# Recurrent heads: square before the table load, prefix scans in two runs, a later output norm, and a later state wait

## What was changed

ScalarE squares half 1 of a head that has a successor ahead of the last table load of that head, not behind it. VectorE's eight scans of the next head become two runs of four. The first stays behind the state update of slot 2; the second, with the keys' multiply in front of it, stands behind the scores of slot 3 and ahead of that slot's state update. GpSimd waits for the run that it needs. The norm of half 0 moves from behind slot 5 to behind the scores of slot 6, ahead of that slot's state update. TensorE waits for the carried state at the product that reads it, behind the projection.

```diff
--- before.py
+++ after.py
@@ -761,8 +761,8 @@
                     exponents(par, 3)
                     if nxt:
                         head_tile(h + 1, 2)
-                        pool.wait_ge(g("bb_ready"), hh + 2)
                         for j in range(3):
+                            pool.wait_ge(g("bb_ready"), (hh + 1) * 2 + 1 + j // 2)
                             pool.wait_ge(g("u_ready"), hh * 7 + 2 * j + 2)
                             apart(pool)
                             exponents(1 - par, j)
@@ -773,7 +773,7 @@
 
                 split_in(L * WP_A + 1, 0, i0 + 3)
                 head_tile(0, 3)
-                pool.wait_ge(g("bb_ready"), L * HEADS + 1)
+                pool.wait_ge(g("bb_ready"), L * HEADS * 2 + 2)
                 apart(pool)
                 exponents(0, 0)
                 exponents(0, 1)
@@ -1075,8 +1075,6 @@
                         nc.tensor.matmul(psum[2][:, SC_NEAR:SC_NEAR + P], EX[:, j, EX_KNEAR, t2], EX[:, j, EX_QNEAR, t2], start=True, stop=True)
                         pe.wait_ge(g("ki_ready"), hh * 8 + c + 1)
                         nc.tensor.transpose(psum[3][:, P:2 * P], EX[:, j, EX_END, t2], ident)
-                        if c:
-                            pe.wait_ge(g("st_ready"), hh * 7 + c)
                         nc.tensor.transpose(psum[3][:, 2 * P:3 * P], IT[:, par, cs], ident).then_inc(g("sd_ready"), 1)
                         if c == 0 and not first:
                             head_sum(hh - 1, 1)
@@ -1092,6 +1090,7 @@
                         o = psum[4 + c // 4][:, (c % 4) * P:(c % 4) * P + P]
                         last = nc.tensor.matmul(o, KI[:, c2, 1, :], AT[:, c2, :], start=True, stop=c == 0)
                         if c:
+                            pe.wait_ge(g("st_ready"), hh * 7 + c)
                             last = nc.tensor.matmul(o, state[:, :], EX[:, j, EX_START, c2 * P:c2 * P + P], start=False, stop=True)
                         if c % 4 == 3:
                             last.then_inc(g("o_ready"), 1)
@@ -1605,6 +1604,8 @@
                             norm_rstd(hh, 0)
                         if nxt:
                             head_item(h + 1, 1 - par, c)
+                            if c == NSLOT - 1:
+                                norm_square(hh, 1)
                             if c in (1, 3, 7):
                                 nc.scalar.preload_act_table_set(LOG_EXP)
                         else:
@@ -1614,8 +1615,8 @@
                             for m in range(6):
                                 if LAST_KS * c < (m + 1) * DT <= LAST_KS * c + LAST_KS:
                                     last_item(m)
-                    norm_square(hh, 1)
                     if not nxt:
+                        norm_square(hh, 1)
                         norm_rstd(hh, 1)
 
                 head_item(0, 0, 0, 0)
@@ -2113,14 +2114,17 @@
                 V.memset(lnc[:, :], -math.log(LN_SCALE))
                 link(V.memset(AT[:, :, :], 0.0))
 
-                def cumulate(h, par):
-
-                    dve.wait_ge(g("lnf_ready"), L * HEADS + h + 1)
-                    V.tensor_scalar(KB[:, par, :], KB[:, par, :], oml[:, bass.ds(h, 1)], None, ALU.mult)
-                    for c in range(NSLOT):
+                def cumulate(h, par, half):
+
+                    if half:
+                        V.tensor_scalar(KB[:, par, :], KB[:, par, :], oml[:, bass.ds(h, 1)], None, ALU.mult)
+                    else:
+                        dve.wait_ge(g("lnf_ready"), L * HEADS + h + 1)
+                    for c in range(4 * half, 4 * half + 4):
                         last = V.tensor_tensor_scan(BB[:, par, c * P:c * P + P], BB[:, par, c * P:c * P + P], lnc[:, :], 0.0, ALU.add, ALU.add)
                     last.then_inc(g("bb_ready"), 1)
-                    dve.wait_ge(g("bb_ready"), L * HEADS + h + 1)
+                    if half:
+                        dve.wait_ge(g("bb_ready"), (L * HEADS + h) * 2 + 2)
 
                 def weighted(qq, par, j, late):
 
@@ -2195,18 +2199,21 @@
                             last = [apply(step) for step in beside][-1]
                             if late:
                                 last.then_inc(g("kx_ready"), 1)
+                        if c == 3 and nxt:
+                            cumulate(h + 1, 1 - par, 1)
+                        if c == 6:
+                            normed(hh, h, 0)
                         if c < NSLOT - 1:
                             carry(hh, par, c)
                         if c == 0 and not first:
                             normed(hh - 1, h - 1, 1)
                         if c == 2 and nxt:
-                            cumulate(h + 1, 1 - par)
-                        if c == 5:
-                            normed(hh, h, 0)
+                            cumulate(h + 1, 1 - par, 0)
                     if not nxt:
                         normed(hh, h, 1)
 
-                cumulate(0, 0)
+                for part in range(2):
+                    cumulate(0, 0, part)
                 dve.wait_ge(g("lvl_in"), L * 16 + 16)
                 for step in weighted(L * HEADS * 4, 0, 0, False):
                     apply(step)
```

## What the kernel has to compute

```python
def hybrid_layer(x, w_in, w_out, g_pre, g_post, lb, g_head, sinks):
    h = rms_norm(x, g_pre)
    proj = jnp.einsum('bsd,de->bse', h, w_in)
    q_h, f_h, i_h, z_h, q_a, k_a, v_a, z_a = jnp.split(proj, SPLIT_POINTS, axis=-1)
    o_h = hgrn2(q_h, f_h, i_h, lb)              # 8 heads of 128
    o_h = rms_norm(o_h, g_head).reshape(B, S, HG_WIDTH) * jax.nn.silu(z_h)
    ...
def hgrn2(q, f_logit, i, lb):
    ...
    bc = jnp.cumsum(gc, axis=3)                 # of log f, within a chunk
    def step(state, xs):
        qch, kch, vch, b = xs
        ...
        scores = jnp.einsum('bhtd,bhsd,bhtsd->bhts', qch, kch, decay)
        o = jnp.einsum('bhts,bhsv->bhtv', scores, vch)
        o = o + jnp.einsum('bhtd,bhdv->bhtv', qch * jnp.exp(b), state)
        state = jnp.exp(b_last[:, :, 0, :])[..., None] * state + \
            jnp.einsum('bhsd,bhsv->bhdv', kch * jnp.exp(b_last - b), vch)
        return state, o
```

## The kernel as it stood

| | |
|---|---|
| median of 3 runs | 3491.35 us (3487.02 to 3492.61) |
| profiled execution: time, span | 3491.04 us, 3489.2 us |
| TensorE matmul busy | 3322.3 us (95%) |
| VectorE busy | 2052.5 us (59%) |
| ScalarE busy | 1569.8 us (45%) |
| GpSimd busy | 1450.2 us (42%) |
| chain that ended last, TensorE's share | 72% |
| its costliest line, L1035 | 24% |

### Its profile

One profiled execution on the slowest core, in us unless ns is written; L12 is line 12 of the kernel. 1 busy time (PEld: TensorE's weight loads), 2 busy tenths in 40 slices (PEclk: granted clock), 3 DMA queues, 4 the chain that ended last, 5 costly groups with the idle time before them and its releaser, 6 DMA issues.

```text
span 3489.2 us, 57739 instructions
## 1 busy us (share of the span) xinstructions
PE 3322.3 (95%) x18080; PEld 2717.4 (78%) x18080; DVE 2052.5 (59%) x5228; ACT 1569.8 (45%) x3221; POOL 1450.2 (42%) x1830
## 2 busy tenths in 40 slices
PE   8999999999999999999999999999998999999988
PEld 6888887666788888887666788987886799888866
DVE  5766765666346676765667345166665332676653
ACT  6545443444245545443444244145554332556543
POOL 6555654332624555554332621223344222333352
PEclk9999999999999999999999999999999999999999
DMA  5111112111321111112111222111112422111124
GB/s 154 37 31 36 30 37 59 45 37 31 100 89 57 31 37 30 36 30 64 44 39 31 94 95 79 64 51 27 46 53 66 148 86 68 44 39 45 41 83 149
DMA packets 217930, 206.31 MB, mean 59 GB/s; under 512 B 17948, under 2 KB 185260, under 8 KB 216668
## 3 DMA queue, kind: packets, MB, share of 16 engines
q1 hardware_dynamic: 197536, 137.80, 13.9%
q0 software_dynamic: 12208, 47.03, 3.8%
q10 hardware_dynamic: 7920, 18.19, 1.6%
HBM read 148.04 MB, written 37.01 MB: 53 GB/s over the span
## 4 chain that ended last, share of the span: by engine, by line
PE 72%; DVE 14%; issue 5%; ACT 5%; DMA 2%; POOL 1%; DVEq 0%; SPq 0%; ACTq 0%; POOLq 0%
PE banks L1035 24%; PE banks L1322 7%; PE banks L1256 5%; PE banks L1204 5%; PE banks L1228 4%; PE banks L1409 3%; PE banks L1344 3%; PE banks L1150 2%; PE banks L1400 2%; PE banks L1160 2%; PE banks L1283 2%; PE banks L1172 2%; PE banks L1073 2%; DVE SM L2273 1%; PE banks L1386 1%
## 5 line engine op out<-in xcount | busy, mean ns | idle before, releaser
L1035 PE MATMUL banks<-H,whi 128*128 128x512 f32 x3200 | 1038.0, 406 | 5.0 <-ACT VT L1546 3.9
L1035 PEld LDWEIGHTS banks<-H,whi 128*128 128x128 f32 x3200 | 572.9, 188 | 175.6 <-issue 66.1
L1035 PE MATMUL banks<-H,wlo 128*128 128x512 f32 x1600 | 627.7, 392 | 0.0
L688 POOL CAST whi<-raw 128x1024 fp32r<-128x1024 f32 x150 | 164.3, 1095 | 881.6 <-PE banks L1035 369.4
L691 POOL TENSOR_TENSOR wlo<-raw,whi 128x256 fp32r<-128x256 f32 (+1 forms) x246 | 398.8, 1637 | 12.1
L1322 PE MATMUL banks<-H,whi 128*128 128x346 f32 (+1 forms) x1536 | 377.9, 329 | 2.5 <-ACT VK L1761 1.5
L1035 PEld LDWEIGHTS banks<-H,wlo 128*128 128x128 f32 x1600 | 301.2, 188 | 66.8
L2434 DVE TENSOR_SCALAR_CACHE_REDUCE SP<-banks 128x346 f32<-128x346 f32 (+3 forms) x432 | 200.7, 512 | 222.7 <-PE banks L1387 221.9
L1322 PEld LDWEIGHTS banks<-H,whi 128*128 128x128 f32 x1536 | 269.5, 191 | 9.8 <-issue 6.7
L1688 ACT ACTIVATE SM<-SM,stt 128x256 f32<-128x256 f32 (+1 forms) x256 | 124.8, 488 | 320.0 <-DVE stt L2278 320.0
L2144 DVE TENSOR_TENSOR EX<-EX,QB 128x128 f32<-128x128 f32 (+1 forms) x448 | 249.4, 580 | 1.9
(11 more groups left out here) (311 smaller groups left out, 7384.2 us busy)
## 6 DMA issues: line engine op xcount, KB each, us to landing
raw<-in_w_in SPq DMA_DIRECT2D x148, 512.0 KB, 3.7
raw<-in_w_out SPq DMA_DIRECT2D x64, 256.0 KB, 2.6
XT<-x_resident POOLq DMA_DIRECT2D x18, 512.0 KB, 4.0
x_resident<-XT POOLq DMA_DIRECT2D x18, 512.0 KB, 2.9
raw<-in_w_out SPq DMA_DIRECT2D x18, 512.0 KB, 4.9
RQ<-QR SPq DMA_DIRECT2D x112, 64.0 KB, 2.0
XB<-x_resident POOLq DMA_DIRECT2D x14, 512.0 KB, 4.7
SR<-cat_resident SPq DMA_DIRECT2D x16, 448.0 KB, 3.6
```

Source lines behind the costliest of these rows:

```text
L688: link(nc.gpsimd.tensor_copy(hi, src))
L1035: last = nc.tensor.matmul(bank(half if bk is None else bk), w[:, slot, k, :], H[:, part, a:a + 512], start=k == 0 and n == 0, stop=k == DT ...
```

## Forecast, written ahead of the run

TensorE was taken to bound the recurrent heads. Waits of 21.5 us (13.0 before the norm's sum, about 8.5 for scores) plus 3 us from pipeline restarts made about 24 us less: 3467 us, range 3460 to 3480 us.

## Measured

The changed kernel takes 3455.12 us, the median of 5 runs (3449.37 to 3455.94), against 3491.35 us, the median of 5 runs of the kernel before.

What follows compares the result with a forecast made beforehand.

Steps and rivals of the forecast that it cites:

- its recorded waits there would go: TensorE in the recurrent heads: all 13.0 us before the norm's sum and about 8.5 of 9.9 us before the scores' product go.
- at some 40 places may give back 3 us more: Restarting TensorE's pipeline at some 40 places may give back 3 us beyond the 21.5 us of waits.
- the later state wait frees nothing by itself: TensorE before transposes and state's product: no idle time recorded, so moving the wait only lets VectorE's state update come later free.
- GpSimd's weight split might hold up slot 6's scores: Slower case: split holds slot 6's scores, second scans delay slot 4; 16 heads lose some 2.3 us each, 3505 us.

## Afterwards

### Why the direction was right and the size was not

The forecast was 3467 us, 24 us less than before, with 3460 us as the lower end of its range; measured were 3455.12 us, 36 us less. The kernel became faster because two kinds of TensorE waits in the recurrent heads went away, and because each had cost more than the idle time that the profile records for it: 17.0 us went with the square that came behind a table load (13.0 us recorded), and 14.7 us with scores that VectorE began late behind scans and norm, in slots 3 and 6 (7.2 us recorded). With the square moved alone, the kernel took 3472.09 us against 3489.11 us; with all but that move, 3470.3 us against 3487.25 us.

**That TensorE bounds the heads, and that its recorded waits there would go: right.** Of the 13.0 us before the norm's sum nothing was left, and the score waits fell from 9.9 to 2.7 us. That is 20.2 us, where 21.5 us were forecast: the waits in the first slots of both layers stayed, 1.34 us each, and the forecast had left room for one of them.

**That restarting TensorE "at some 40 places may give back 3 us more": this term was mis-sized, and it is why the forecast of 24 us fell short of 36 us.** No row stood behind the 3 us; the slots lost 12.4 us more than the recorded 20.2 us. The price of a wait above its recorded idle time is not 0.08 us, as 3 us over 40 places would make it, but 0.26 to 0.29 us. The slot at a head boundary (slot 0 of a head that follows another) fell by 1.23 us when a recorded 0.94 us went; the slot behind the scans by 0.55 and the one behind the norm by 0.58 us for some 0.3 us each. One place shows what the price is made of. First the timeline of TensorE before, at a head boundary and at a late score; then the same two places after.

```profile
323.40 0.27 PE L1080 MATMUL banks<-cst,IT 128*128 128x128 f32 x1
324.61 1.13 PE L1107 MATMUL banks<-sqh,cst 128*128 128x512 f32 x2 [0.94 <-ACT sqh L1577]
325.19 1.01 PE L1035 MATMUL banks<-H,whi 128*128 128x512 f32 x2
...
313.42 0.39 PE L1035 MATMUL banks<-H,wlo 128*128 128x512 f32 x1
314.12 0.48 PE L1093 MATMUL banks<-AT,KI 128*128 128x128 f32 x2 [0.31 <-DVE AT L2168]
314.44 0.39 PE L1095 MATMUL banks<-EX,state 128*128 128x128 f32 x2
```

```profile
254.74 0.27 PE L1078 MATMUL banks<-cst,IT 128*128 128x128 f32 x1
254.85 1.02 PE L1106 MATMUL banks<-sqh,cst 128*128 128x512 f32 x2
255.31 1.03 PE L1035 MATMUL banks<-H,whi 128*128 128x512 f32 x2
...
306.43 0.39 PE L1035 MATMUL banks<-H,wlo 128*128 128x512 f32 x1
306.66 0.38 PE L1091 MATMUL banks<-AT,KI 128*128 128x128 f32 x2
306.88 0.39 PE L1094 MATMUL banks<-EX,state 128*128 128x128 f32 x2
```

Without a wait the sum starts 0.11 us after a transpose whose record lasts 0.27 us; with one, those 0.27 us are all counted as busy before the 0.94 us of idle time begin. That hides 0.16 us. After the wait the next group starts 0.58 us behind the sum instead of 0.46 us, another 0.12 us: from 323.40 to 325.19 are 1.79 us, from 254.74 to 255.31 are 0.57 us, a difference of 1.22 us. The score's wait is the same: 1.02 us from 313.42 to 314.44 against 0.45 us, 0.57 us lost where 0.31 us are recorded. The two parts of the price, the overlap of a matmul with its successor and the slower start after the wait, are read from starts. TensorE's weight loads (PEld) at the boundary, before and after, bear on the second part:

```profile
324.61 0.30 PEld L1107 LDWEIGHTS banks<-sqh,cst 128*128 128x128 f32 x2 [1.18 <-ACT sqh L1577]
```

```profile
254.74 0.30 PEld L1106 LDWEIGHTS banks<-sqh,cst 128*128 128x128 f32 x2
```

Without a wait the load begins 0.11 us ahead of the sum's first matmul; with one, load and matmul begin together at 324.61, so the load is no longer covered by the matmul before. That it is all that holds the first pair back is not shown. As to the first part, the Trainium skill, page "TensorE: Matmul & The Clock Gate", section "Step-by-step: what each phase is for", says that a matmul's drain overlaps the fill of the next one, so that one standing alone costs more than one in a stream; the trace agrees (0.27 us long, 0.11 us apart).

In numbers: 38 recorded waits went (14 boundaries, 24 score waits), with 20.2 us of idle time; at 0.27 us each above that, they cost 30.5 us. Delays that no row records, such as a slot 3 of 7.72 instead of 7.47 us in the first head of a layer, and the 0.9 us that went with the later state wait, make up most of the rest to the 32.6 us that the slots lost. The price is paid once a wait and does not grow with it: with a second table load ahead of the square in the kernel before, recorded idle time and boundary slot both rose by 1.3 us in twelve of fourteen places. The last few microseconds, to 36 us, lie outside the heads, where single runs of one kernel differ by more. In the profiled runs the clock fits them: outside the heads it stood at the lower level, half of full speed, for 5.4 us less after than before, which would be 2.7 us by an estimate, and 2.6 us are missing. That the change has to do with it is not shown.

**That the later state wait frees nothing by itself but lets the state update come later at no charge: right to within a microsecond, and it weighed more than the forecast said.** Alone in the kernel before it gave 0.9 us of slot time (ratio 0.999, interval 0.9979 to 1.0001). With the wait put back to its early place in the changed kernel, all the gain was gone (3489.59 us): TensorE then waited 14.4 us for the state and lost 32.5 us in slots 4 and 7.

**That GpSimd's weight split might hold up slot 6's scores, and the second scans delay slot 4, to 3505 us: multiplies were long beside the split, but TensorE waited for neither.** GpSimd's split, and a multiply of VectorE that stands among the copies of slot 4's scores and ran beside it:

```profile
286.62 2.41 POOL L691 TENSOR_TENSOR wlo<-raw,whi 128x1024 fp32r<-128x1024 f32 x1
286.80 2.38 DVE L2148 TENSOR_TENSOR EX<-EX,QB 128x128 f32<-128x128 f32 x1
```

Others like it take 0.28 us. Yet slot 4's scores are complete at 291.00 us and TensorE comes to their product at 291.72; the slot stays at 8.34 us. In slot 6 one such multiply takes 1.25 us, the scores are complete at 305.27 us, and TensorE's last matmul ahead of their product starts at 306.43. The norm's own multiply fell from 2.49 to 0.94 us in its new place.

### What to carry to other kernels

Where an engine is pipelined, take the worth of a wait from start to start, against the same place without a wait, and not from its idle column: here waits recorded at 20.2 us cost over 30 us, and short waits cost relatively more than long ones (0.57 us for 0.31 us, 1.23 us for 0.94 us, 2.52 us for 2.23 us). Put a load or a batch of work that only serves later steps behind the result that the busiest engine waits for, and move each wait down to the instruction that reads the data. A move that is worth nothing alone can be what the others stand on: price parts of a change by taking them out of the whole as well as by adding them alone.

### What the hardware showed that was not expected

TensorE's granted clock can fall around a single wait of about 2.2 us, and need not. With a second table load ahead of the square, TensorE waited 2.1 to 2.23 us at each of 14 head boundaries, and in the profiled run the clock fell at two of them. At one it was 0.50 of full speed, the 1.2 GHz level, from 1520.1 to 1523.4 us, beginning half a microsecond before the wait of 2.23 us ended; the two matmuls of the sum took 2.08 us instead of 1.13 us, and the slot 1.4 us more. At the other it fell at 1195.8 us, half a microsecond after a wait of 2.10 us had ended. At the other twelve the waits were as long and the clock stayed at the 2.4 GHz level, as it did throughout the heads of the kernel before, with waits of 0.94 us at the same boundaries. That the wait alone brings the fall is not shown.

ScalarE's table load took 1.28 us in each of the 128 records of the kernel before, and no more: at the head boundary its successor starts 0.01 us after it, as the square did at 323.96 us behind a load that began at 322.67 us.
